# Context steps placed behind the turned activations, closing sums between the front's chunks, the mean's sums behind a gate

### What does this kernel compute?

```python
mod = jax.nn.silu(c) @ w_ada + b_ada                     # front: 6 x 1024 modulations, in 16 chunks
h = rms_norm(x, norm1_g) * (1.0 + scale1) + shift1
...
gu = xe @ w_gate_up[e] + b_gate_up[e]                    # each expert: gate and up projection
act = (u + 1.0) * (g * jax.nn.sigmoid(SWIGLU_ALPHA * g))
y = act @ w_down[e] + b_down[e]                          # down projection
...
mu = jnp.mean(xf, axis=-1, keepdims=True)                # layer norm in the convolution branch
var = jnp.mean(jnp.square(xf - mu), axis=-1, keepdims=True)
...
xc = xc + gc1 * rms_norm_2(yc, mix_post_g[l])            # context residual
hc2 = modulate(rms_norm_2(xc, ffn_pre_g[l]), shc2, scc2) # context norm
```

### What does the change do?

Three edits. `_place` gets a table, `STANDS`: the heavy step that ends the context's output product and residual (`wo` 3) and the one that ends the norm of the gated branch (`gv` 3) may stand only at B or B2, the context's second norm (`n2`) and the variance (`var`) only at l3, the mean (`mu`) only at l2 or l3. In front, the closing sums of a chunk are issued between the products of the later chunks, so that three chunks of six are left after the last product. In the two whole layers, the column sums of the mean are issued behind the second gate group of the attention branch, not ahead of it.

```diff
@@ -164,6 +164,7 @@
 TAKES = {"l0": 1 / 3, "l4": 1 / 3, "B2": 1 / 3}
 AHEAD = 15.0
 FIRST_AHEAD = 5.0
+STANDS = {("wo", 3): ("B", "B2"), ("gv", 3): ("B", "B2"), ("n2",): ("l3",), ("var",): ("l3",), ("mu",): ("l2", "l3")}
 LATENCY = {("score", "prob"): 5.5, ("gv", "sv"): 7.0, ("wo", "n2"): 0.0, ("n2", "h2"): 9.0, ("mu", "var"): 6.0, ("var", "out"): 9.0, ("ff2", "res2"): 0.0}
 AT_CHUNK = {"A": 4, "A2": 8, "B": 8, "B2": 12}
 
@@ -225,7 +226,7 @@
                 continue
             if e >= LASTB or engine * loads_all <= loads * engine_all + (AHEAD if narrow(e) or w != "A" else FIRST_AHEAD) * engine_all:
                 for line in (side, heavy) if 8 - len(side) < (len(place_heavy) - MODS_FROM) / MODS_EVERY else (heavy, side):
-                    if line and ready(line[0]) and (len(heavy) > (HELD_BACK if e < LASTB else 2 if e == LASTB else 0) or line is side):
+                    if line and w in STANDS.get(line[0], PLACES) and ready(line[0]) and (len(heavy) > (HELD_BACK if e < LASTB else 2 if e == LASTB else 0) or line is side):
                         place[e, w] = line.pop(0)
                         place_heavy.append(place[e, w])
                         engine += HEAVY_TIME if line is heavy else 2.0
@@ -236,7 +237,7 @@
                         break
         elif e or w not in ("l0", "l1"):
             for s in light:
-                if ready(s):
+                if w in STANDS.get(s, PLACES) and ready(s):
                     light.remove(s)
                     place[e, w] = s
                     engine += LIGHT_TIME
@@ -815,14 +816,19 @@
                     i = mm(ps[64 * (k % 2):64 * (k % 2) + 64, b, 0:MODW], condb[:, k, :], w[:, k, :], start=(k < 2), stop=(k >= KD - 2))
                 i.then_inc(*mark("modulation_full", ("full", ("front", g))))
 
+            def close_sum(b, m, g, key):
+
+                pe.wait_ge(*at(("part", g)))
+                for j in range(MODF):
+                    f = MODF * m + j
+                    i = mm(ps[:, b, f:f + 1], part1(g)[:, j * P:(j + 1) * P], ones[:, 0:1], start=True, stop=True)
+                if key:
+                    i.then_inc(*mark("modulation_full", ("full", key)))
+
             def close_sums(key, chunks, b):
 
                 for m, g in enumerate(chunks):
-                    pe.wait_ge(*at(("part", g)))
-                    for j in range(MODF):
-                        f = MODF * m + j
-                        i = mm(ps[:, b, f:f + 1], part1(g)[:, j * P:(j + 1) * P], ones[:, 0:1], start=True, stop=True)
-                i.then_inc(*mark("modulation_full", ("full", key)))
+                    close_sum(b, m, g, key if m == len(chunks) - 1 else None)
 
             def turn(src, key, n, ready, first=0):
 
@@ -834,10 +840,16 @@
                 i.then_inc(*mark("turned", ("full", key)))
 
             pe.wait_ge(*at("front_cond"))
+            b = claim("aux", "ada")
+            shut = 0
             for g in BY_TENSOR:
                 front_product(g)
-            pe.wait_ge(*at("cst"))
-            close_sums("ada", range(EARLY), claim("aux", "ada"))
+                if shut == 0:
+                    pe.wait_ge(*at("cst"))
+                for m in range(shut, g):
+                    close_sum(b, m, m, "ada" if m == EARLY - 1 else None)
+                shut = g
+            close_sum(b, EARLY - 1, EARLY - 1, "ada")
 
             for k in range(KD):
                 turn(lambda t: xn1[:, t, k * P:(k + 1) * P], ("h1", k), TT, ["xn1"])
@@ -1463,9 +1475,9 @@
 
                 def branch(br, src, ready, between=None, after_gate=None):
                     for g in range(2):
+                        features(CH["gate", br, l, g], 2, hx, N, (L, "gate", br), 4 * g)
                         if g and between:
                             between()
-                        features(CH["gate", br, l, g], 2, hx, N, (L, "gate", br), 4 * g)
                         if g == 0 and after_gate:
                             after_gate()
                         features(CH["out", br, l, g], 2, lambda k: src[:, k, 0:N], N, (L, "out", br), 4 * g,
```

### Where does the old version spend its time?

One profiled execution on the slowest core, in us unless ns is written; L12 is line 12 of the kernel. 1 busy time (PEld: TensorE's weight loads), 2 busy tenths in 40 slices (PEclk: granted clock), 3 DMA queues, 4 the chain that ended last, 5 costly groups with the idle time before them and its releaser, 6 DMA issues.

```text
span 2827.6 us, 39102 instructions
## 1 busy us (share of the span) xinstructions
PE 2709.1 (96%) x15450; PEld 1925.8 (68%) x15450; DVE 1361.8 (48%) x2993; ACT 482.8 (17%) x1024; POOL 105.8 (4%) x139
## 2 busy tenths in 40 slices
PE   7989999999999998999999999999999999989998
PEld 3565567666755643777544877586998866676997
DVE  5765214554312112000103578746766679565666
ACT  1221102232011011111010111411211121411211
POOL 0000000000000000000001000011000000021000
PEclk9989999999999999999999999999999999999999
DMA  9557899999999998999999544135445534046442
GB/s 378 223 233 308 331 395 410 419 395 388 416 419 364 416 409 350 398 405 417 418 416 372 188 160 149 60 138 201 171 163 192 223 149 149 30 172 220 158 167 90
DMA packets 114119, 781.80 MB, mean 276 GB/s; under 512 B 13968, under 2 KB 16272, under 8 KB 22800
## 3 DMA queue, kind: packets, MB, share of 16 engines
q1 hardware_dynamic: 98496, 724.61, 64.3%
q0 software_dynamic: 7888, 41.83, 4.0%
q10 hardware_dynamic: 7552, 12.83, 1.2%
HBM read 770.94 MB, written 8.27 MB: 276 GB/s over the span
## 4 chain that ended last, share of the span: by engine, by line
PE 85%; DVE 9%; DMA 2%; ACT 2%; issue 2%; POOL 0%; SPq 0%; DVEq 0%; ACTq 0%; POOLq 0%
PE ps L792 16%; PE ps L1045 13%; PE ps L1170 8%; PE ps L1041 7%; PE ps L1583 6%; PE ps L1589 6%; PE ps L804 5%; PE ps L1145 5%; PE ps L1359 4%; PE ps L1555 2%; DVE area L2560 2%; PE ps L1435 2%; PE ps L833 1%; PE ps L865 1%; PE ps L1230 1%
## 5 line engine op out<-in xcount | busy, mean ns | idle before, releaser
L792 PE MATMUL ps<-area,ring 128*128 128x256 f32 x2368 | 519.0, 382 | 1.4 <-ACT area L3286 1.1
L792 PEld LDWEIGHTS ps<-area,ring 128*128 128x128 f32 x2368 | 452.9, 192 | 65.8 <-ACT area L3286 1.5
L1045 PE MATMUL ps<-area,ring 128*128 128x256 f32 x1408 | 313.0, 380 | 0.9 <-DMA ring<-stream 0.9
L1045 PEld LDWEIGHTS ps<-area,ring 128*128 128x128 f32 x1408 | 264.2, 190 | 43.0 <-issue 8.7
L1170 PE MATMUL ps<-ring,area 128*64 128x512 f32 x936 | 209.6, 600 | 0.0
L2560 DVE SCALAR_TENSOR_TENSOR area<-area,cols 128x256 f32<-128x256 f32 x480 | 198.7, 478 | 1.1
L804 PE MATMUL ps<-ring,area 128*128 128x512 f32 x448 | 193.9, 593 | 0.0
L1041 PE MATMUL ps<-ring,area 128*128 128x256 f32 x864 | 191.6, 380 | 1.7 <-issue 1.7
L1041 PEld LDWEIGHTS ps<-ring,area 128*128 128x128 f32 x864 | 162.2, 190 | 26.5 <-issue 5.0
L1145 PE MATMUL ps<-ring,area 128*32 128x256 f32 x2656 | 156.6, 384 | 8.6 <-ACT area L3200 6.1
L1170 PEld LDWEIGHTS ps<-ring,area 128*64 128x64 f32 x936 | 65.9, 138 | 136.8 <-issue 136.0
(11 more groups left out here) (442 smaller groups left out, 3158.1 us busy)
## 6 DMA issues: line engine op xcount, KB each, us to landing
ring<-stream SPq DMA_DIRECT2D x624, 1024.0 KB, 9.4
area<-stream SPq DMA_DIRECT2D x42, 1024.0 KB, 11.2
area<-modulation SPq DMA_DIRECT2D x16, 1536.0 KB, 7.2
area<-shared_modulation POOLq DMA_DIRECT2D x24, 1024.0 KB, 7.3
area<-stream POOLq DMA_DIRECT2D x4, 1024.0 KB, 14.8
expert_rows<-area ACTq DMA_DIRECT2D x32, 128.0 KB, 7.2
area<-gain_rows POOLq DMA_DIRECT2D x4, 512.0 KB, 4.0
expert_rows<-area ACTq DMA_DIRECT2D x60, 32.0 KB, 6.0
```

The costliest lines, as they stand in the source:

```text
L792: i = mm(ps[:, b, 0:n], w[:, k % 4, j * P:(j + 1) * P], rhs(k), start=(k == 0), stop=(k == 4 * kgs - 1))
L1045: ins = mm(ps[:, b, j * SEQ:(j + 1) * SEQ], w[:, k, j * P:(j + 1) * P], src, start=(k == 0), stop=(k == KD - 1))
```

### What were the times without the change?

| what | value |
|---|---|
| time of the kernel, median of 3 | 2832.05 us |
| profiled execution: its time, its span | 2829.38 us, 2827.6 us |
| TensorE busy | 2709.1 us (96%) |
| TensorE weight loads busy (they overlap) | 1925.8 us (68%) |
| VectorE, ScalarE, GpSimd busy | 1361.8, 482.8, 105.8 us |
| moved by DMA | 781.80 MB, mean 276 GB/s |
| mean granted clock of TensorE | 0.981 of full |
| chain that ended last: PE, DVE, DMA, ACT | 85%, 9%, 2%, 2% |

### What was expected?

It took TensorE to bound the kernel, busy in 2709.1 of 2827.6 us. Copy 15, mean's sums 5 and front 2 make 22 us off 2832, of which it took 19: 2813 us, range 2797 to 2833.

### Faster or slower?

The kernel needs nearly the same time, 0.29% more.

The changed kernel takes 2841.22 us (median of 10 runs, 2837.97 to 2844.83) where the kernel before took 2833.02 us beside it: ratio 1.0029, 95% interval 1.0020 to 1.0039. It is slower by 8.2 us. The profiled execution has a span of 2839.1 us against 2827.6, 11.5 us more.

| stretch | before | after | difference |
|---|---|---|---|
| front and first attention | 267.2 | 263.3 | -3.9 |
| 32 experts with the context woven in | 1285.3 | 1295.0 | +9.7 |
| whole layer 0, up to its feed-forward part | 443.5 | 450.7 | +7.2 |
| the rest: its feed-forward part, layer 1 | 831.6 | 830.1 | -1.5 |

The account below looks back on a forecast made before the run.

Parts of the forecast that it names:

- the front: Before the experts: 9 of 18 closing sums move under transfers, 2.3 us less behind the last chunk, perhaps 2 seen.
- the mean's sums: Whole layers: column sums waited 7.8 us for GpSimd; behind a gate group about 6 us come back, 5 in the sum.
- the copy: Experts: down projections waited 27 us for ScalarE's copy of the turned activations; 12 to 18 us expected back, 15 summed.
- The step that failed: Experts: the weight stream can follow, since the slice with the long wait moved 350 GB/s where others move 419.
- a rival: Context steps: a held residual or norm pushes all behind it, new 14 us stall plus late weights, 2842 us; slower 0.10.
- the held steps give every later one another place: Experts: the rest of the 27 us has other causes or returns as waits elsewhere, since steps behind held ones move.
- the chain from the mean to the variance: Whole layers: centring, squares and GpSimd's sums must fit under one product group before the variance, costing 0 to 2 us.
- Its figure for a gate group: Whole layers: 32 matmuls of 382 ns, 12.2 us, longer than the longest wait for GpSimd, 6.0 us.

### Why was the prediction wrong?

It forecast 2813 us, 19 to 22 us less; the kernel took 2841.2, 8.2 us more. Of three terms one, the front, was too small but right in direction, one, the mean's sums, had the wrong sign, and the largest, the copy, was won and then lost again.

**The main cause.** The table of places (`STANDS`) starves narrow experts, those whose own matmuls take half the time, with all 12 chunks of weights. What fills TensorE's time there are context products, heavy steps of the context's work that are woven in, each with one chunk more. It holds the variance back from expert 14 to 15, and all steps that follow in the list move with it, the residual and the second norm too. So two narrow experts, 16 and 22, had one context product each instead of four; with four, TensorE works about as long as the 16 chunks take to arrive (40.8 against 40.1 us). TensorE stood there for 9.0 and 8.2 us, 7.9 and 7.8 of it for weights, in pieces of at most 2.1 us, and was busy at half clock for 8.3 and 11.4 us; the work left out came back in later experts, which were bound by TensorE already. The expert stage took 9.7 us more. With the narrow experts fed again, and all of the held steps but the mean still behind the copy, it took 1270.4 us instead of 1295.0 and the kernel 2816.0 instead of 2841.2; 24.3 of these 24.6 us are the idle time and the half clock of the two experts. With the mean and the variance held back alone on the kernel before, the kernel was as much slower as with the whole change (ratio 1.0034, 95% interval 1.0019 to 1.0049, against 1.0029), and with the residual and the norms held back alone, which moves no work out of experts 16 and 22, it was faster than before by 0.8% (0.9921).

**The copy of the activations.** TensorE's down projection waited for ScalarE's copy of the turned activations, 27.1 us in all, and the prediction put 12 to 18 us of it to the credit of the change. That mechanism was right, and the waits fell even further, by 22 us, to 5.1. The long one can be read in the trace of the kernel before, expert 19 (start us, us, engine, line):

```profile
1055.49 1.06 ACT L2923 ACTIVATE area<-area 128x1024 f32<-128x1024 f32 x1
...
1062.41 1.06 ACT L2923 ACTIVATE area<-area 128x1024 f32<-128x1024 f32 x1 [2.81 <-DVE area L2100]
...
1067.04 0.20 ACT L2930 ACTIVATE stats<-stats 128x1 f32<-128x1 f32 x1 [3.49 <-DVE stats L1627]
...
1068.67 0.58 ACT L3200 ACTIVATE area<-ps 128x512 f32<-128x512 f32 x1
...
1069.31 9.18 PE L1359 MATMUL ps<-ring,area 128*64 128x512 f32 x32 [14.05 <-ACT area L3200]
```

The transposed activations were ready at 1055, the copy came at 1068.67 behind the residual and the second norm, which go back and forth between ScalarE and VectorE.

**The step that failed** is the next one, that the stream of weights must be able to follow and so can, drawn from one slice that moved 350 GB/s where others move 419. A rate over a slice says nothing of an expert. Counted per expert, 12 chunks and one more are 13.6 MB, 32.5 us at the 420 GB/s that the stream reaches, and TensorE was busy for 24.9 us in them. The prediction also named a rival: a held residual or norm pushes all behind it, and a new stall as long as the old 14 us makes it 2842 us. That the time came out at 2841.2 is in part luck. The pushing was right, but the step that did harm was the variance, the residual and norms held back alone made the kernel faster, and in place of one long stall came many short waits. That the held steps give every later one another place was said, but the new order was not worked out.

**The clock was left out.** The sum has no term for it. In the experts TensorE's idle time was the same before and after (46.1 and 44.6 us). Its busy time was not: 30.0 us of it instead of 14.6 were at 1.2 GHz, which costs 7.7 us of the 9.7. The page TensorE: Matmul & The Clock Gate in the Trainium skill (Part 1, HAM oscillation) describes a kernel whose waits for DMA between short groups of products keep bringing the clock down. The mean granted clock of 0.85 and 0.81 in the two starved experts agrees, with waits of at most 2.1 us.

**The mean's sums**, issued behind the second gate group of the attention branch and not ahead of it, were to give 5 us back and cost 5.3 us (2841.2 us with them behind the gate, 2835.9 with them put back). The prediction counted what TensorE would do under the wait and the chain from the mean to the variance, but not who drains these products: ScalarE, whose program has the mean's squares first. So four gates filled their four banks of PSUM, and the next product waited 5.6 us in each layer, where the old waits were 1.8 us and 6.0 us. With the drain put ahead of the squares the change works as it was thought: the kernel with all else of the change took 2829.1 us, 6.7 us less than with the sums put back.

Its figure for a gate group, 32 matmuls of 382 ns or 12.2 us, was a misreading that did no harm. The 382 ns are how long one record of the trace lasts, and records overlap; and one matmul of the program leaves two of them. Between the mean's and the variance's sums of layer 0 the kernel before has two groups, 128 records in 27.79 us, so 13.9 us each:

```profile
1865.96 27.79 PE L792 MATMUL ps<-area,ring 128*128 128x256 f32 x128
```

**The front** was to give 2 us by 9 of the 18 closing sums, 2.3 us, taken from behind the last product. The term is too small for the same reason: 18 sums are 36 records. TensorE before (first line) and after (the rest):

```profile
33.27 5.47 PE L824 MATMUL ps<-cst,area 128*128 128x1 f32 x36
```

```profile
18.66 0.83 PE L824 MATMUL ps<-cst,area 128*128 128x1 f32 x6
...
25.83 1.50 PE L824 MATMUL ps<-cst,area 128*128 128x1 f32 x12
...
33.01 2.17 PE L824 MATMUL ps<-cst,area 128*128 128x1 f32 x18
```

What stands behind the last product fell from 5.47 to 2.17 us, by 3.3 us, and VectorE has the closed sums at 35.2 instead of 38.8 us. The stretch up to the experts took 263.3, 263.5, 267.7 and 262.3 us in the four kernels with the sums between the chunks, and 267.2, 266.6, 266.7 and 267.3 in the four without: some 3.5 us at the medians, with one execution out of four that shows none.

By the medians of the kernels' times, the table alone cost 6.3 us, the front on top of the table gave 2.7 us back (2838.6 to 2835.9), and the mean's sums cost 5.3 us. The intervals of the single steps are some 3 us wide, so the size of each is loose; the signs of the table and of the mean's sums are clear.

### What carries over to other kernels?

Where a list of steps is served in order, a rule that holds one step back moves every step behind it: work out the new order and compare, block by block, bytes over the rate of the stream with the busy time of the engine. Fill goes first where a block is short of work, and no block should be left with much less work than its weights take to arrive. Before a product is moved ahead of a wait, look at the program of the engine that drains it: a bank that is freed behind the very wait that you step over gives the wait back.

### What did the runs show of the hardware?

In most of these experts, short waits went with more half-clock time than one long one. In the kernel before, the one wait of 14.0 us in expert 19 was followed by only 4.2 us of busy time at 1.2 GHz. In the changed kernel, waits of 8.2 us in expert 22, none over 1.9 us, came with 11.4 us of it, and the 11.3 us that TensorE stood in experts 15 and 16, 2.3 and 9.0, with 11.7 us of it. It isn't a fixed price: with the table alone, 8.5 us of waits in expert 22 came with 5.8 us at half clock. With mean and variance held back alone, 32 us more at half clock cost 16 us, against 2.3 us of added idle time.

How much clock is lost differs between executions of the same order of work. Four kernels have the whole table: the changed one, the one with the mean's sums put back, the one with the gates drained first and the one with the table alone. In the experts they had 30.0, 32.9, 46.1 and 36.0 us at half clock, and 21.0, 20.3, 11.1 and 14.8 us of waits for weights, and yet took 1295.0, 1295.7, 1295.0 and 1291.5 us. So the length of the stage is the sounder measure, and the split between waits and clock isn't to be read from one trace alone. Why it shifts from one to the other stays open.
